# Attention on head pairs in row and column halves, with 8x16 query tiles and the weights normalised on DVE

**Profiler page.** One profiled execution on the slowest core, in us unless ns is written; L12 is line 12 of the kernel. 1 busy time (PEld: TensorE's weight loads), 2 busy tenths in 40 slices (PEclk: granted clock), 3 DMA queues, 4 the chain that ended last, 5 costly groups with the idle time before them and its releaser, 6 DMA issues. The chain is left out here.

```text
span 1108.0 us, 17956 instructions
## 1 busy us (share of the span) xinstructions
PE 993.0 (90%) x5964; PEld 713.0 (64%) x5964; DVE 496.0 (45%) x1288; ACT 336.7 (30%) x713; POOL 281.5 (25%) x423
## 2 busy tenths in 40 slices
PE   6999999999999999998999998469999999989910
PEld 6989999887777777776689998443333333333300
DVE  4795510000888866566755554921211211111138
ACT  1550113111655554454444443101111111111122
POOL 0320000020333311216400000014555554535322
PEclk9999999999999999999899999579999999989965
DMA  8584110100722243222111123924789999997456
GB/s 360 220 242 149 38 48 28 38 0 9 288 77 76 76 185 107 91 85 83 38 45 57 62 74 132 376 78 165 287 330 400 418 420 414 404 415 290 176 217 250
DMA packets 52089, 200.92 MB, mean 181 GB/s; under 512 B 12224, under 2 KB 27200, under 8 KB 39496
## 3 DMA queue, kind: packets, MB, share of 16 engines
q0 software_dynamic: 22464, 117.48, 26.9%
q1 hardware_dynamic: 29576, 82.79, 20.8%
HBM read 244.00 MB, written 29.62 MB: 247 GB/s over the span
## 5 line engine op out<-in xcount | busy, mean ns | idle before, releaser
L651 PE MATMUL ps<-wgu,xgT 128*64 128x512 f32 x832 | 188.6, 607 | 11.9 <-DMA wgu<-in_w_gu,ixg 9.8
L651 PEld LDWEIGHTS ps<-wgu,xgT 128*64 128x64 f32 x832 | 62.0, 140 | 134.4 <-issue 133.0
L1402 POOL TENSOR_TENSOR qz<-qall,kt 128x128 f32<-128x128 f32 x128 | 50.8, 418 | 376.3 <-PE ps L487 209.5
L799 ACT ACTIVATE pb<-pb,asm 128x385 f32<-128x385 f32 (+3 forms) x128 | 85.8, 670 | 122.6 <-DVE asm L1093 122.4
L487 PE MATMUL ps<-ks,qz 128*128 128x512 f32 (+3 forms) x320 | 121.4, 478 | 0.7 <-ACT kall L768 0.7
L671 PE MATMUL ps<-wd,hidT 128*64 128x512 f32 x416 | 95.0, 598 | 2.0 <-DVE hidT L1346 2.0
L372 PE MATMUL ps<-wh,hh 128*128 128x256 f32 x320 | 92.2, 288 | 0.0
L373 PE MATMUL ps<-wh,hl 128*128 128x256 f32 x320 | 91.2, 285 | 0.0
L374 PE MATMUL ps<-wl,hh 128*128 128x256 f32 x320 | 91.1, 285 | 0.0
L1346 DVE COPY hidT<-ps 128x256 f32<-128x256 f32 x26 | 11.0, 424 | 174.1 <-PE ps L658 174.1
L517 PE MATMUL ps<-kt,pb 128*128 128x128 f32 (+1 forms) x464 | 76.7, 284 | 10.1 <-ACT pb L799 5.0
(11 more groups left out here) (224 smaller groups left out, 1891.6 us busy)
## 6 DMA issues: line engine op xcount, KB each, us to landing
adaC<-in_w_ada SPq DMA_DIRECT2D x16, 1024.0 KB, 4.9
wf<-in_w_in SPq DMA_DIRECT2D x9, 1024.0 KB, 4.9
adaA<-in_w_mix_ada SPq DMA_DIRECT2D x4, 2048.0 KB, 20.3
wgu<-in_w_gu POOLq DMA_DIRECT2D x4, 2048.0 KB, 11.1
yab<-y_dram SPq DMA_DIRECT2D x8, 1024.0 KB, 12.4
bias_dram<-bias_b SPq DMA_DIRECT2D x8, 640.0 KB, 5.6
bias<-bias_dram SPq DMA_DIRECT2D x8, 640.0 KB, 4.0
xs<-in_x SPq DMA_DIRECT2D x2, 2048.0 KB, 27.4
```

The lines of the kernel that those rows point to most:

```text
L651: mm = pe.matmul(ps[rows, u, :], xgT[u][:, k, rows], wgu[u + 2 * h][:, k, :], start=(k == 0), stop=(k == K - 1))
L799: act.activation(row, row, ACT.Exp, bias=asm[:, n:n + 1], scale=-1.0, accum_out=asm[:, 16 + n:17 + n]).then_inc(exp_ok, 1)
L1402: pool.tensor_tensor(dst, src, bc(kt[:, C_HEAD + kind:C_HEAD + kind + 1], 1, P), ALU.mult).then_inc(staged, 1)
```

**Starting point.**

- time, median of 3 runs: 1110.18 us (1108.29 to 1113.18)
- the profiled execution, its own time: 1109.85 us
- its span: 1108.0 us, 17956 instructions
- PE, PEld busy: 993.0 us (90%), 713.0 us (64%)
- DVE, ACT, POOL busy: 496.0 us (45%), 336.7 us (30%), 281.5 us (25%)
- mean granted PE clock: 0.95
- DMA: 200.92 MB, mean 181 GB/s

**Task.**

```python
h = rmsnorm(x, g_pre_mix) * (1 + scale_a) + shift_a      # scale, shift, gate: silu(c) @ w_ada + b_ada
qkv = h @ w_in                                            # 1024 x 2304
# NA, per query of the grid: keys of its clamped 8 x 16 window
logits = q @ k_win * d ** -0.5 + rpb[head, dr, dc]
na = softmax(logits) @ v_win
# SW, per block of 128 queries: keys of blocks b-1, b, b+1, masked to |distance| <= 128
p = softmax(concat([logits, sink]))[..., :-1]
sw = p @ v_band
mix = concat([rmsnorm(na, beta_na), rmsnorm(sw, beta_swa)]) @ w_out
x = x + gate_a * rmsnorm(mix, g_post_mix)
h = rmsnorm(x, g_pre_ffn) * (1 + scale_f) + shift_f
x = x + gate_f * rmsnorm(hierarchical_moe(h), g_post_ffn) # top-1 group of 4, top-2 of its 8 experts
```

**Patch.** Attention now takes 64 steps (4 pairs of SW, then 4 of NA, 8 query tiles each), and a step handles both heads of a pair. The scores of head j use the 64 rows of PE that hold the head's queries and keys, with no zeroed copies, and the output of head j goes to 64 columns of PE, with the values as weights, so that the output comes out turned (features on partitions). NA query tiles are 8 rows by 16 columns of the grid, with a key box of 11 or 12 rows by 24 or 32 columns (264 to 384 keys). Weights are normalised before they are turned, both heads on DVE. There are two buffers of weights for each head. PE's order in step s is: scores of s+1, turn the weights of s, output of s-1.

The turned output takes no transposes before the output projection; its squares are summed by ACT, DVE and a one-column product on PE, the two root-mean-squares scale the two halves of the projected result, and beta is multiplied in by POOL. The sums over `w_ada` move from attention to the projection, with eight products on PE that sum over partitions. The bias tables are a gathered input, added to a mask by POOL; the products, the store and the loads of the bias tables are gone. V goes to DRAM once and comes back in the layout of the key boxes. The weights of the projection are split in place, in two buffers.

```diff
             def qk(s):
+                na, p, a = unit(s)
+                if s >= 2:
+                    pe.wait_ge(logits_ok, 2 * s - 2)
+                for j in range(2):
+                    q = qall[HD * j:HD * j + HD, 4 * na + p, P * a:P * a + P]
+                    pe.matmul(ps[:, 2 * (s % 2) + j, 0:keys(s)], q, key_rows(s, j), start=True, stop=True).then_inc(qk_mm, 1)
+
+            def turn_weights(s):
+                for j in range(2):
+                    pe.wait_ge((norm_a, norm_b)[j], s + 1)
+                    if s >= 1:
+                        pe.wait_ge(pt_ok, 2 * s - 1 + j)
+                    for i, (c, n) in enumerate(chunks(s)):
+                        mm = pe.transpose(ps[0:n, 4 + j, P * i:P * i + P], pb[j][s % 2][:, c:c + n], ident)
+                    mm.then_inc(pT_mm, 1)
+
+            def weigh(s):
+                pe.wait_ge(pt_ok, 2 * s + 2)
...
+                for i, (c, n) in enumerate(of):
+                    for j in range(2):
...
+                        mm = pe.matmul(ps[HD * j:HD * j + HD, 6 + s % 2, 0:P], v, pt[j][s % 2][0:n, P * i:P * i + P],
+                                       start=(i == 0), stop=(i == len(of) - 1))
                 mm.then_inc(pv_mm, 1)
...
+            for s in range(STEPS):
+                if s + 1 < STEPS:
+                    qk(s + 1)
+                turn_weights(s)
...
+                if s >= 1:
+                    weigh(s - 1)
...
-            def o_transposes(t):
...
+            weights(0)                      # ACT: two exponentials with their sums
+            for s in range(STEPS):
+                if s + 1 < STEPS:
+                    weights(s + 1)
+                turned(s)                   # ACT: two copies of turned weights
...
+            def invert(s):                  # DVE
+                at = 2 * (s % 4)
+                dve.wait_ge(exp_ok, 2 * s + 2)
+                dve.reciprocal(asm[:, 16 + at:18 + at], asm[:, 8 + at:10 + at]).then_inc(inv_ok, 1)
+
+            def normed(s, j):               # DVE
+                at, row = 2 * (s % 4) + j, pb[j][s % 2][:, 0:keys(s)]
+                dve.tensor_scalar(row, row, asm[:, 16 + at:17 + at], None, ALU.mult).then_inc((norm_a, norm_b)[j], 1)
...
+            for s in range(STEPS):
+                if s + 1 < STEPS:
+                    scores(s + 1, 0)
+                invert(s)
+                if s + 1 < STEPS:
+                    scores(s + 1, 1)
+                dve.wait_ge(inv_ok, s + 1)
+                normed(s, 0)
+                normed(s, 1)
+                if s >= 2:
+                    o_copy(s - 2)
```

More of the change, by code:

```diff
@@ L38 @@
 N_IN = 9
[L39 to L40 removed]
+STEPS = 64
+N_ADA = 16
 MAXB = 80
@@ L72, with na_kind, na_place @@
 R_HP, R_CMP, R_NB, R_NBW, R_NP, R_HIT, R_END = 2448, 1056, 1072, 1080, 1208, 1216, 2464
[L75 to L86, removed]
+V_BADA, V_G, V_C, V_BETA = 0, 16, 24, 32
+V_END = 40
+NA_KEYS = ((11, 24), (11, 32), (11, 24), (12, 24), (12, 32), (12, 24))
+NA_AT = tuple(sum(r * w for r, w in NA_KEYS[:i]) for i in range(7))
+NA_LAST = (0, 2, 3, 4, 6, 7)
+def na_kind(a):
+    return 3 * (a // 4) + (0, 1, 1, 2)[a % 4]
+def na_place(a):
+    return 4 * (a // 4), (0, 8, 24, 40)[a % 4]
 def bc(ap, axis, n):
@@ L134, in build @@
         tmq = sbt("tmq", [P, T, 512], F32, 154)
         tmk = sbt("tmk", [P, T, 256], F32, 178)
-        rt1 = sbt("rt1", [P, CH], F32, 22)
-        rt2 = sbt("rt2", [P, CH], F32, 23)
+        rt1 = sbt("rt1", [P, CH], F32, 138)
+        rt2 = sbt("rt2", [P, CH], F32, 139)
         qall = sbt("qall", [P, 8, S], F32, 138)
[L139 to L154, removed]
+        kall = sbt("kall", [P, 4, S], F32, 170)
@@ new lines, in build @@
+        kfar = sbt("kfar", [P, 2, S], F32, 130)
+        rpbm = sbt("rpbm", [P, 8, 512], F32, 10)
+        vwin = sbt("vwin", [P, 4, 4, 512], F32, 26)
+        ot = sbt("ot", [P, K, S], F32, 58)
+        biasf = sbt("biasf", [P, 2 * NA_AT[6]], F32, 90)
+        nmask = sbt("nmask", [P, NA_AT[6]], F32, 104.5)
+        pb = [[sbt(f"pb{j}{i}", [P, 385], F32, 111.75 + 1.5625 * (2 * j + i)) for i in range(2)] for j in range(2)]
+        pt = [[sbt(f"pt{j}{i}", [P, 384], F32, 118 + 1.5 * (2 * j + i)) for i in range(2)] for j in range(2)]
@@ L160, in build @@
[L160 to L163, removed]
+        woh = [sbt(f"woh{i}", [P, K, CH], F32R, (146, 10, 18, 162)[i]) for i in range(4)]
+        ob = [sbt(f"ob{i}", [P, K, P], F32, 130 + 4 * i) for i in range(2)]
+        mh = [sbt(f"mh{i}", [P, K, P], F32R, 90 + 4 * i) for i in range(2)]
+        ml = [sbt(f"ml{i}", [P, K, P], F32R, 98 + 4 * i) for i in range(2)]
@@ L164, in build @@
+        osq = sbt("osq", [P, 4, P], F32, 200)
+        red = [sbt(f"red{i}", [P, 2, P], F32, (128.25, 8.75)[i]) for i in range(2)]
+        xb = [sbt(f"xb{i}", [P, D], F32, 106 + 4 * i) for i in range(2)]
+        h2 = [sbt(f"h2{i}", [P, D], F32, 114 + 4 * i) for i in range(2)]
+        h2T = sbt("h2T", [P, K, P], F32, 122)
         x1 = sbt("x1", [P, T, D], F32, 26)
-        lg = sbt("lg", [P, T, 36], F32, 136.75)
-        wrt = sbt("wrt", [P, K, 36], F32, 66)
+        lg = sbt("lg", [P, T, 36], F32, 127.125)
@@ L178, in build @@
         wgu = [sbt(f"wgu{i}", [P, K, 512], F32, 138 + 16 * i) for i in range(LANES)]
-        wd = [sbt(f"wd{i}", [P, 2, D], F32, (10, 18, 66, 74)[i]) for i in range(LANES)]
+        wd = [sbt(f"wd{i}", [P, 2, D], F32, (10, 18, 74, 82)[i]) for i in range(LANES)]
         xg = [sbt(f"xg{i}", [P, D], F32, 106 + 4 * i) for i in range(2)]
@@ L240, in build, with unit, keys, chunks @@
         out_put = sem("out_put")
[L242 to L271, removed]
+        def unit(s):
+            return s >= STEPS // 2, s % (STEPS // 2) // 8, s % 8
+        def keys(s):
+            na, _, a = unit(s)
+            if na:
+                rows, cols = NA_KEYS[na_kind(a)]
+                return rows * cols
+            return P * sw_window(a)[1]
+        def chunks(s):
+            na, _, a = unit(s)
+            n = 4 * NA_KEYS[na_kind(a)][1] if na else P
+            return [(c, min(n, keys(s) - c)) for c in range(0, keys(s), n)]
         block = ctx.enter_context(nc.Block())
@@ L321, in next_bias, with next_ada @@
[L321 to L331, removed]
+            def next_ada(n):
+                if n >= 2:
+                    sp.wait_ge(adaC_used, n - 1)
+                sp.dma_start(adaC[n % 2][:, :, :], w_ada[n]).then_inc(adaC_in[n % 2], 16)
@@ new lines, in _ @@
+            next_ada(3)
+            next_win(4)
+            for n in range(4, 9):
+                next_ada(n)
+            next_win(5)
+            for n in range(9, 13):
+                next_ada(n)
+            next_win(6)
+            sp.wait_ge(proj_out, 40)
+            sp.dma_start(v_dram.rearrange("(t p) d -> p t d", p=P), vraw[:, :, :]).then_inc(v_saved, 16)
+            for n in range(13, N_ADA):
+                next_ada(n)
+            next_win(7)
+            sp.wait_ge(v_saved, 16)
@@ L332, in _ @@
+            for ct in range(4):
+                cols, first = NA_KEYS[na_kind(ct)][1], na_place(ct)[1]
+                for c in range(4):
+                    sp.dma_start(vwin[0:4 * cols, ct, c, :], v_rows[4 * c:4 * c + 4, first:first + cols, :]).then_inc(vwin_in, 16)
             for n in range(3):
+                next_row(n)
+            sp.wait_ge(qk_mm, STEPS)
+            for n in range(2):
                 sp.dma_start(wof[n][:, :, :], w_out[n]).then_inc(wout_in[n], 16)
[L334 to L338, removed]
-                next_b(hp + 4)
-                next_bias(2, hp, 7)
@@ L341, in _ @@
-            sp.wait_ge(adaC_used, 15)
-            sp.dma_start(wof[3][:, :, :], w_out[3]).then_inc(wout_in[3], 16)
-            sp.wait_ge(adaC_used, 16)
+            sp.wait_ge(g_used, 3)
             sp.dma_start(wrt[:, :, :], w_router).then_inc(router_in, 16)
+            sp.wait_ge(qk_mm, STEPS + 32)
+            for n in range(2, 4):
+                sp.dma_start(wof[n][:, :, :], w_out[n]).then_inc(wout_in[n], 16)
             for t in range(T):
                 if t == 0:
-                    sp.wait_ge(pv_mm, 128)
+                    sp.wait_ge(pT_mm, 2 * STEPS)
+                    sp.wait_ge(bias_ok, 48)
@@ L377, in _ @@
             pe.wait_ge(const_in, 16)
-            pe.wait_ge(vec_in, 48)
-            def bias_products(groups):
-                for g in groups:
-                    if g >= 4:
-                        pe.wait_ge(bias_ev, g - 3)
-                    for c in range(4):
-                        kc = 4 * g + c
-                        sel = kt[0:63, C_SEL + 63 - kc:C_SEL + 191 - kc]
-                        mm = pe.matmul(ps[:, g % 4, 112 * c:112 * c + 112], sel, rcol[:, :], start=True, stop=True)
-                    mm.then_inc(bias_mm, 1)
-            bias_products(range(16))
+            pe.wait_ge(vec_in, 32)
             pe.wait_ge(ada_in[3], 16)
@@ L479, in qk @@
-            def qk(n, u0, s0, window, orders):
-                a, j = n // 2, n % 2
```

(241 more changed lines are left out.)

574 lines of the change are left out of this document (202 added, 372 removed).

**Effect.** The edit cost 2.7% of the run time.

| | before | after |
|---|---|---|
| time, median | 1111.56 us (4 runs) | 1141.89 us (4 runs, 1135.88 to 1145.4) |
| ratio to before | | 1.0271, 95% interval 1.0218 to 1.0324 |
| span of the profiled execution | 1108.0 us | 1141.8 us |
| start to the first product of the projection | 58.8 us | 55.4 us |
| from there to the first scores | 216.5 us | 227.5 us |

A forecast was written before the change was run, and what follows sets the result against it. The prediction took a serial PE-DVE loop of 4.3 us a step to bound attention; 1110 - 9 (attention) - 6 (start) + 8 (projection) - 10 (output projection) = 1093 us, range 1050 to 1138.

The forecast's parts named there:

- attention at 9 us less than before: Attention: 64 steps of 4.3 us make 275 us, 9 us less than the 284 us read for the old kernel.
- PE sets the pace before, and its own work falls from about 4.4 to 2.9 us for two units: Attention: PE set the old pace; its own work per two-unit step falls to about 2.9 us, alone promising 100 us.
- Column halves overlap: Attention outputs: passes pair up in column halves of PE, as the expert products do, at 0.23 us per 512-column pass.
- The order closes a loop, 2.1 us of DVE and 2.2 us of PE, 4.3 us a step, 275 us in all: Attention: scores, DVE's mask additions, inversion and normalisation, then PE's turning and outputs run serially before the next scores.
- The way to the other side: halves that don't overlap and a slow normalisation, a loop of 5.1 us, 1145 us: Attention: strongest way to a slower kernel, with attention 326 us and about 1145 us in all; slower had chance 0.32.
- 0.7 us for the two normalisations: Attention, DVE part of the loop: normalising both heads takes 0.7 us a step, estimated without a profile row.
- Attention took 284 us before: Old kernel: attention read from profile rows as running from about 272 to 556 us, 284 us.
- 6 us less at the start: Start of the kernel: 6 us saved as the bias tables leave DVE and PE.
- 8 us more in the projection for the sums over partitions: Projection: eight sums over partitions, two PE passes of 0.51 us each, add 8 us.
- 10 us less in the output projection: Output projection: losing 64 turned blocks of 0.16 us each saves 10 us.

**Why the prediction was wrong: the loop was foreseen, its clock, POOL and the output projection were not.**

The forecast was 1093 us with a range of 1050 to 1138; measured were 1141.89 us, against 1111.56 before.

The main cause of the outcome is that the new attention runs as one serial loop between PE and DVE. PE made the scores of the next step only behind the turned weights and the outputs, so DVE waited for PE 173.8 us and PE for DVE 103.2 us within 315 us of attention, and the 76 us of PE's and 72 us of DVE's busy time that went from the stage bought nothing. With only the scores moved one step further ahead, and the same work, the kernel took 1016.5 us, 125 us less, and attention 188.5 us instead of 315.3.

On top of that loop the lower clock cost what turned a small gain into a loss. In the loop PE was idle a third of the time; in NA its granted clock fell to 0.50, and an NA step that took 3.90 us at the full clock took 5.91 us, with the same wait for DVE in it. With four idle products per step to fill PE's wait, attention's clock stayed at 0.98, attention took 276.3 us instead of 315.3, and the kernel took 1106.6 us, 0.4% faster than before instead of 2.7% slower.

Between the sum of the forecast and the profiled execution (1143.6 us) lie 51 us. The sum had attention at 9 us less than before, and it took 19.4 us more: 28 us of the miss, which is 40 us that attention took over the forecast 275, less the 12 us by which the old attention had been read too short. The output projection with the routing makes 17 us, the projection 3 and the start 3.

Point by point:

- *PE sets the pace before, and its own work falls from about 4.4 to 2.9 us for two units.* Right, and by more than forecast: over attention PE was busy 284.6 of 296 us before (4.4 us for two units); in the kernel with the scores further ahead it was busy 162.5 us in 64 steps (2.5 us).
- *Column halves overlap.* Right: an output pass held PE 0.07 us after and 0.13 us before.
- *The order closes a loop, 2.1 us of DVE and 2.2 us of PE, 4.3 us a step, 275 us in all.* The loop is right. The step that failed is the sum's silent assumption that PE keeps its full clock in a loop that leaves it idle for a third of the time: attention took 315.3 us, and 39 us of that went when the clock was held up. The 276.3 us that were left come near the 275 by luck. An undisturbed SW step of 384 keys took 4.18 us, but as 1.6 us of DVE and 2.6 us of PE, because PE starts on head 0's weights while DVE normalises head 1's; and steps with fewer keys are shorter, so that eight in a row took 3.94 us on average, about 252 us for 64 (an estimate). Steps that POOL disturbed made up the difference.
- *The way to the other side: halves that don't overlap and a slow normalisation, a loop of 5.1 us, 1145 us.* The measured time came near it for another reason. The halves do overlap, and the normalisation was slow only beside POOL.
- *0.7 us for the two normalisations.* Right when POOL is still (0.75 us for 384 keys). Beside POOL a single one took up to 3.0 us, and the prediction had no term for it. With 36 of POOL's 48 bias additions left out attention took 287.4 us, 28 us less; with the clock held up as well that edit was worth 8.7 us of attention. So about 19 of the 28 us came by way of the clock, and 9 us directly. In the kernel with the clock held up, POOL's splitting of the output projection's weights stretched two further steps to 10.3 and 9.1 us, where their neighbours took 4 to 5 us.
- *Attention took 284 us before.* It was read from coarse rows; from the first scores to the first product of the output projection it was 295.9 us. This error made the forecast gain 12 us too small, and so hid part of the miss.
- *6 us less at the start.* 3.4 us.
- *8 us more in the projection for the sums over partitions.* 11.0 us. The records of each of the eight pairs of passes are 1.02 us long, as foretold; the rest goes with PE's waits in the stage, 5.4 us against 2.6 before, of which 2.2 us are one wait for DVE at its beginning.
- *10 us less in the output projection.* This failed too: output projection and routing took 7.4 us more. The 64 turned blocks went, but PE's busy time in the stage fell by 0.9 us only (136.8 to 135.8), with 32 one-column products for the sums of squares new in it (4.1 us), and its idle time rose by 8.3 us (27.8 to 36.1). Among the new waits are one for ACT's copy of the half result (2.5 us), one for the sums of squares (1.2 us), and one of 4.8 us for DVE's copy of the router's logits, which now have one bank instead of two. No run took them away one by one.

The Trainium skill, in "SBUF — State Buffer", section "Who interferes with whom", says that a DVE `tensor_scalar` in a two-port mode and a GpSimd instruction exclude each other for a whole instruction, and that a DVE instruction with at most one SBUF input outside those modes doesn't contend. The trace agrees: 3.00 us for a normalisation that ends 0.16 us behind a POOL instruction of 4.50 us, and 0.43 us for the addition out of PSUM beside it. The normalisation is also the faster of the two per key: from 256 to 384 keys its mean grows from 0.35 to 0.42 us, and that of the addition from 0.48 to 0.61 us. No run here changed the form of the normalisation to test that mechanism alone.

The Trainium skill, in "TensorE: Matmul & The Clock Gate", section "HAM oscillation — how this bites in real kernels", tells of a kernel whose PE waits for a DMA after each short burst of products and has its clock lowered each time, and advises an order of the products that leaves no such wait between them. The measurement agrees in direction: 0.75 over attention with the waits, 0.98 with them filled. In this kernel, though, the clock stayed at 0.50 for the 90 us from 462 to 552 us with waits of at most 1.52 us between one group of products and the next. What in the loop brings the clock down at one time and not at another is open.

**What to carry to other kernels.**

Before counting what a change saves on each engine, write down the order of each queue and follow one value around: if the next step's first product stands behind this step's last result, the step costs the sum of the engines and not the longest, and issuing that product one step earlier was worth 125 us here. Follow it for each size of step, and count what a third engine does to the operations in it: a sum that comes out near can hold two errors that cancel. A stage that leaves PE waiting must be costed at both of its clocks, since a loop that leaves it idle a third of the time lost 39 of 315 us to the lower one. Keep long GpSimd instructions away from a DVE instruction that reads and writes SBUF and stands on the critical loop: with the clock held up, 36 bias additions on POOL still cost 9 us of attention.

**What the runs showed of the hardware that was not expected.**

- The granted clock stood at 0.50 in the stretches from 462 to 552 us although PE was busy 76% of them (22.9 of 30 us) and never waited more than 1.52 us between groups of products there. In the stretches from 312 to 432 us, with PE busy 58 to 64%, it was 0.89 to 1.00; with the waits filled and PE busy 87 to 90%, it was 1.00. At the low clock the same products fill more of the time, so a high busy share beside a low clock is no sign that PE is well used. One NA step at the low clock, and behind it the same step of the next pair at the full one. The waits for DVE are the same (1.40 and 1.44 us), and from turn to turn it is 5.91 us and 3.90 us:

```profile
514.94 1.51 PE L500 MATMUL ps<-kt,pb 128*96 128x128 f32 x6 [1.40 <-DVE pb L1050]
516.38 1.55 PE L516 MATMUL ps<-pt,vwin 96*64 96x128 f32 x12
517.86 1.55 PE L491 MATMUL ps<-kfar,qall 64*128 64x352 f32 x4
520.85 1.89 PE L500 MATMUL ps<-kt,pb 128*128 128x128 f32 x6 [1.44 <-DVE pb L1050]
...
564.57 0.86 PE L500 MATMUL ps<-kt,pb 128*96 128x128 f32 x6 [1.40 <-DVE pb L1050]
565.36 0.88 PE L516 MATMUL ps<-pt,vwin 96*64 96x128 f32 x12
566.17 0.86 PE L491 MATMUL ps<-kfar,qall 64*128 64x352 f32 x4
568.47 0.88 PE L500 MATMUL ps<-kt,pb 128*128 128x128 f32 x6 [1.44 <-DVE pb L1050]
```

- Adding 256 products that nobody reads made the kernel after 35 us faster (1141.9 to 1106.6 us).
- A normalisation of 0.42 us at the median took up to 3.0 us beside one POOL instruction, and in other runs up to 4.7 us, while a DVE addition out of PSUM beside the same POOL instruction took its usual 0.43 us.
